# A decoder layer with 32 experts: the first gather split by expert pairs, and the end reordered

## The chip, the cores and the metric

The kernel runs on one core of a Trainium2 chip. Its engines are TensorE (PE; its weight loads are shown apart as PEld), VectorE (DVE), ScalarE (ACT), GpSimd (POOL) and SyncE (SP), which mostly issues DMAs. The metric is the device time of one launch in microseconds (us), lower is better, as the median of three runs.

## The reference

512 tokens of width 1024 go through one layer with three residual parts. The first is a mixing part (an RG-LRU branch and a pooling branch). The second is a mixture of experts: each token picks one of four groups and two of its eight experts, so 1024 rows are spread over 32 experts, each a SwiGLU of three matrices of 2 MB. The third is a per-layer input `p`, gated. The parts that the change touches:

```
u = rms_norm(h, norm_ffn_g)
xblk = rows of u that picked expert e
hidden = silu(xblk @ w_gate_e[e]) * (xblk @ w_up_e[e])
h = h + sum over the two picks of gate * (hidden @ w_down_e[e])
u = rms_norm(h, norm_ple_g)
h = h + sigmoid(u @ w_ple_gate) * (p @ w_ple)
out = rms_norm(h, final_norm_g)
```

## The kernel before, in words

The mixing part is dense and fills the first 345 us or so. Then the tokens are routed, and the experts are worked through in eight teams of four (two pairs each; pairs are numbered m from 0 to 15, `PAIRS` = 16). An expert has 64 places (`C`), and the whole expert stage is a loop over rounds, of which these inputs need one.

**Gather.** For a team a 0/1 matrix `pick` (tokens by four experts by 64 places) is made on DVE by comparing an iota with the place of each token (`make_pick`). TensorE multiplies the rows of the tokens by it. The rows are split into a high and a low rounded fp32 part, so each column group `k` (of 8) and token tile `i` (of 4) takes two products: the rows are the weights, 128 x 128, and `pick` is the moving side with 256 columns (`gather_k`, L1719; all products are recorded on the helper's line, L1507). The result lies in banks 4 to 7 and is copied to `xT` by ACT with the norm's gain (`copy_xT`). The first team's gather is done in two halves, since the last two token tiles are routed later. Its first half (32 products) follows the logits of the last tiles. Then come four fillers (`keep_busy`), `places(1)`, which counts the places of the last tiles, and twelve fillers. On DVE `find_places(1)` makes the places and the pick of those tiles, then `rows_split` makes the low part of the last tile. Then TensorE does the second half of the gather and the first gate product.

**Products of the experts.** `gate_or_up(r, n0, m, which)` does the gate (`which` 0) or the up product of a pair; the two experts of a pair are two blocks of 64 weight columns. `down` does the down product. Every fp32 product is recorded as two instructions. ACT and DVE make the hidden rows, `transpose_hidden` turns them, `scale_y` scales the result, and POOL scatters it to memory (L738).

**Weights.** SP loads the 96 matrices in the order in which they are used into nine slots (`LEAD` = 9). Load n waits until load n - 9 has been read, that is until the product that reads it has finished (`wait_expert_read`). The first loads of the round and the last down matrices come in parts, so that a product can start on a part (`part_used`, `last_part`).

**End.** After the last weights SP loads `p` and `w_ple` into a slot that has become free, and the first quarter of `w_ple_gate`. After the last scatter has landed it reads the expert rows back (`y_back`) and loads the other quarters and the final gain. TensorE turns `p` (L1854), multiplies it by `w_ple` in eight products (`ple_product`, by token tile and then by half), turns each finished row tile (`transpose_h2`, L1864), and does the gate products (`ple_gate`). ACT splits the gate's weights into a high part (`gate_high`, L1002) and copies the products of `p` out (`copy_ple`, L1008); DVE makes the low part (`gate_low`, L431), adds the expert rows (`add_choice`, L1435), and combines.

The order on every engine is written out by hand and kept by semaphores. The queues run in order: a wait holds all that is behind it on its engine.

Of the kernel before, what the change touches and what calls it, by code (L numbers as in the profile page):

```python
# [37 lines left out]
def build(nc, x, p, norm_mix_g, w_in, conv_w, conv_b, w_rg, b_rg, w_ig, b_ig, lru_lambda, w_pool, pool_scale,  # L38
# [54 lines left out]
    with ctx:  # L93
# [168 lines left out]

        def y_bank(m, h):

            return bank[h if m < PAIRS - 1 else 4 + h]
# [6 lines left out]
        last_part = [sem(f"last_part{p}") for p in range(3)]  # L272
# [4 lines left out]
        wple_in = sem("wple_in")  # L277
        const_ready = sem("const_ready")
        pool_step = sem("pool_step")
        zero_ready = sem("zero_ready")  # L280
# [91 lines left out]
        pT1_ready = sem("pT1_ready")  # L372
        pT0_ready = sem("pT0_ready")
# [52 lines left out]
        def gate_low(dve, step):  # L426
# [3 lines left out]
            for k in range(ks.start, ks.stop):  # L430
# [3 lines left out]
            ins.then_inc(pg_low_ready, 1)  # L434

        def rows_split(eng, api, i):
# [4 lines left out]
            api.tensor_tensor(rows_low(i), h1_by_k(i), rows_high(i), ALU.subtract).then_inc(rows_low_ready, 1)  # L441
# [54 lines left out]
        def _(sp):  # L496
# [24 lines left out]
            def small_loads():  # L521
# [7 lines left out]
                sp.wait_ge(zero_ready, 1)  # L529
# [47 lines left out]
            with sp.Fori(0, rounds) as r:  # L577
# [37 lines left out]
                with sp.If(n0 < final):  # L615
                    for n in range(LEAD):

                        wait_expert_read(max(range(n, 3 * NE, LEAD)))
                        if n == 0:
                            sp.wait_ge(h1_restored, r * TT + TT)  # L620
                        if n in LEFT_LAST:
# [32 lines left out]
        def _(pool):  # L654
# [16 lines left out]
            nc.gpsimd.memset(diag[:, :, :, :], 0.0).then_inc(zero_ready, 1)  # L671
# [3 lines left out]
            nc.gpsimd.iota(iota[:, :], pattern=[[1, C]], base=0, channel_multiplier=0,  # L675
# [4 lines left out]
            pool.wait_ge(const_ready, 8)  # L680
# [67 lines left out]
        def _(act):  # L748
# [207 lines left out]

            def copy_xT(at, k):
# [19 lines left out]
            with act.Fori(0, rounds) as r:  # L977
                n0 = act.snap(r * PAIRS)
                for k in range(KD):
                    copy_xT(n0 * 2, k)  # L980
                act.wait_ge(rounds_ready, 1)
                act.reg_load(rounds, rounds_i[0:1, 0:1])
                for team in range(TEAMS):
# [6 lines left out]
                    if team < TEAMS - 1:  # L990
                        act.wait_ge(gate_up_psum, n0 + (2 * team + 2))
                        for k in range(KD):
                            copy_xT(n0 * 2 + KD // 2 * (team + 1), k)
                    if team >= 1:
                        scale_y(n0, 2 * team)
                scale_y(n0, PAIRS - 1)
# [9 lines left out]
            def copy_ple(q):  # L1006
                act.wait_ge(ple_psum, q + 1)
                nc.scalar.activation(ple[:, q // 2, (q % 2) * HALF:(q % 2 + 1) * HALF], ple_bank(q)[:, :],  # L1008
                                     ACT.Copy).then_inc(ple_ready, 1)

            act.wait_ge(pT_psum, 1)
            nc.scalar.activation(pT[:, 0, :], bank[6][:, :], ACT.Copy).then_inc(pT0_ready, 1)
            gate_high(0)
# [78 lines left out]
        def _(dve):  # L1092
# [23 lines left out]
            dve.sem_inc(y_stored, 2)  # L1116
            for h in range(2):
# [9 lines left out]
            dve.wait_ge(const_ready, 8)  # L1127
# [20 lines left out]
            after(v.tensor_scalar(rcount[:, :], iota[:, 0:PAD], 1.0, None, ALU.add))  # L1148
# [796 lines left out]
```

## Time and profile before

| | us |
|---|---|
| median of three runs (lowest, highest) | 882.74 (882.72, 883.56) |
| the profiled execution | 881.89 |
| its span | 880.1 |
| busy: PE, PEld | 834.1, 523.1 |
| busy: DVE, ACT, POOL | 340.0, 270.5, 91.4 |

The span runs from the first to the last instruction of the profiled execution; the time around it is 1.8 us. TensorE is busy for 95% of the span, and the transfers of the DMA engines add up to 253.33 MB. The mean granted clock of TensorE is 0.988 of full speed. A row of the timeline gives the start, the duration, the engine, the source line, the operation with what it writes and reads, and how many equal instructions were merged; in brackets stands how long the engine was idle before it and what released it.

### The profile page before, as it was taken

To read this page: it belongs to the slowest core of one execution; us is meant where nothing else is said; L and a number is where in the kernel's file an instruction comes from. 1 tells how busy PE (TensorE), PEld (TensorE's weight loads), DVE (VectorE), ACT (ScalarE), POOL (GpSimd) and SP (SyncE) were. 2 spreads that over 40 slices of the span, in tenths; PEclk is the share of its full clock that TensorE was granted. 3 is DMA by queue.
4 is the path that set the end of the run, shared out by engine and by line. 5 is a ranking of instruction groups with operands and counts; after the bars stand their busy time and mean duration, and the time that the engine had idled before them with its cause. 6 is when DMAs were issued, how large, how long until landed. Compare 5 with 4: busy or idle time off the path is not lost.

```text
span 880.1 us, 10387 instructions
## 1 busy us (share of the span) xinstructions
PE 834.1 (95%) x4297; PEld 523.1 (59%) x4297; DVE 340.0 (39%) x484; ACT 270.5 (31%) x393; POOL 91.4 (10%) x68
## 2 busy tenths in 40 slices
PE   7999999999999999999999999989899797789996
PEld 5888888788888888536535354353353353333686
DVE  7899449962652615411020120101101202005765
ACT  7666347733332236202020200101001001000777
POOL 3436370000000003000000000000000000001000
PEclk9999999999999999999999999999899999999998
DMA  8222222211525766799999999999999999999902
GB/s 241 102 85 96 96 95 96 96 49 49 190 96 203 293 269 265 289 426 425 398 425 432 426 427 428 425 428 430 428 428 426 428 426 429 428 421 363 355 5 95
DMA packets 45192, 253.33 MB, mean 288 GB/s; under 512 B 8853, under 2 KB 9945, under 8 KB 31834
## 3 DMA queue, kind: packets, MB, share of 16 engines
q1 hardware_dynamic: 42696, 248.21, 69.5%
q0 software_dynamic: 2304, 4.20, 1.2%
q8 instruction: 34, 0.56, 0.3%
q10 hardware_dynamic: 146, 0.27, 0.1%
q14 instruction: 12, 0.10, 0.0%
HBM read 246.37 MB, written 10.49 MB: 292 GB/s over the span
## 4 chain that ended last, share of the span: by engine, by line
PE 70%; DMA 17%; SPq 5%; DVE 4%; ACT 3%; issue 2%; DVEq 0%; ACTq 0%
PE bank L1507 68%; DMA ring<-in_w_down_e_dram 14%; DMA ring<-in_w_ple_gate_dram 2%; SPq L519 1%; SPq L630 1%; DVE ring L1178 1%; DVE ring L1158 1%; PE bank L1761 1%; SPq L532 1%; DMA ring<-in_w_in_dram 1%; ACT ring_rounded L414 0%; PE bank L1864 0%; SPq L527 0%; PE bank L1580 0%; ACT ring L799 0%
## 5 line engine op out<-in xcount | busy, mean ns | idle before, releaser
L1507 PE MATMUL bank<-ring_rounded,ring_rounded 128*128 128x512 f32 (+1 forms) x696 | 244.4, 389 | 0.2 <-DVE ring_rounded L1169 0.2
L1507 PE MATMUL bank<-r_rounded,ring_rounded 128*128 128x512 f32 (+1 forms) x744 | 234.4, 389 | 0.4 <-DVE ring_rounded L1113 0.4
L1507 PEld LDWEIGHTS bank<-r_rounded,ring_rounded 128*128 128x128 f32 x744 | 138.9, 188 | 30.2 <-DVE ring_rounded L1113 0.6
L1507 PEld LDWEIGHTS bank<-ring_rounded,ring_rounded 128*128 128x128 f32 x696 | 130.5, 188 | 27.8 <-issue 0.7
L1507 PE MATMUL bank<-ring,gain 128*64 128x512 f32 x472 | 119.7, 612 | 17.4 <-issue 16.1
L1507 PE MATMUL bank<-ring,hT 128*64 128x512 f32 x400 | 111.0, 617 | 6.3 <-DMA ring<-in_w_down_e_dram 6.3
L1507 PE MATMUL bank<-ring,junk 128*64 128x512 f32 x472 | 115.5, 592 | 0.0
L1507 PEld LDWEIGHTS bank<-ring,gain 128*64 128x64 f32 x472 | 36.8, 140 | 84.2 <-issue 81.7
L974 ACT ACTIVATE r<-bank,factor 128x512 f32<-128x512 f32 x16 | 11.0, 687 | 233.0 <-PE bank L1507 233.0
L1507 PEld LDWEIGHTS bank<-ring,junk 128*64 128x64 f32 x472 | 37.9, 137 | 70.9 <-issue 70.8
L1386 DVE TENSOR_SCALAR r<-bank,factor 128x512 f32<-128x512 f32 x16 | 12.0, 751 | 154.6 <-PE bank L1507 154.6
L419 DVE TENSOR_TENSOR ring_rounded<-ring,ring_rounded 128x2048 fp32r<-128x2048 f32 x21 | 49.0, 2342 | 54.5 <-ACT ring_rounded L414 54.5
L1507 PEld LDWEIGHTS bank<-ring,hT 128*64 128x64 f32 x400 | 34.6, 142 | 52.6 <-issue 46.1
L1507 PEld LDWEIGHTS bank<-pick,r_rounded 128*128 128x128 f32 x512 | 61.9, 192 | 6.5 <-issue 5.7
L414 ACT ACTIVATE ring_rounded<-ring 128x2048 fp32r<-128x2048 f32 x28 | 53.4, 1912 | 38.1 <-DMA ring<-in_w_in_dram 12.2
L1507 PE MATMUL bank<-pick,r_rounded 128*128 128x256 f32 x512 | 63.7, 285 | 0.6 <-DVE pick L1289 0.6
L738 POOL DMA_INDIRECT expert_rows<-r,row_i x16 | 16.6, 1034 | 447.3 <-DVE r L1386 447.3
L1507 PE MATMUL bank<-ring_rounded,r_rounded 128*128 128x512 f32 (+1 forms) x152 | 57.0, 379 | 0.0
L1380 DVE SCALAR_TENSOR_TENSOR sig<-bank,factor,sig 128x512 f32<-128x512 f32 x16 | 12.0, 751 | 107.1 <-PE bank L1507 107.1
L969 ACT ACTIVATE sig<-bank,factor 128x512 f32<-128x512 f32 x16 | 11.0, 687 | 121.7 <-PE bank L1507 113.9
L1376 DVE SCALAR_TENSOR_TENSOR sig<-bank,factor,sig 128x512 f32<-128x512 f32 x16 | 12.0, 750 | 90.0 <-ACT sig L969 90.0
L1507 PE MATMUL bank<-r,hT 128*64 128x512 f32 x80 | 37.0, 617 | 4.7 <-DMA ring<-in_w_down_e_dram 4.7
(239 smaller groups left out, 775.1 us busy)
## 6 DMA issues: line engine op xcount, KB each, us to landing
ring<-in_w_up_e_dram SPq DMA_DIRECT2D x29, 2048.0 KB, 29.6
ring<-in_w_gate_e_dram SPq DMA_DIRECT2D x24, 2048.0 KB, 27.8
ring<-in_w_down_e_dram SPq DMA_DIRECT2D x22, 2048.0 KB, 31.4
ring<-in_w_in_dram SPq DMA_DIRECT2D x18, 1024.0 KB, 7.3
r<-in_w_gate_e_dram SPq DMA_DIRECT2D x5, 2048.0 KB, 25.7
r<-in_w_down_e_dram SPq DMA_DIRECT2D x4, 2048.0 KB, 33.6
ring<-in_w_down_e_dram SPq DMA_DIRECT2D x7, 1024.0 KB, 29.8
ring<-in_w_up_e_dram SPq DMA_DIRECT2D x6, 1024.0 KB, 10.8
```

What stands on the lines that cost most here:

```text
L414: nc.scalar.activation(high_half(n, h), whole_half(n, h), ACT.Copy).then_inc(high_ready, 1)
L419: api.tensor_tensor(low_half(n, h), whole_half(n, h), high_half(n, h), ALU.subtract).then_inc(low_ready[low_engine[n, h]], 1)
L519: sp.dma_start(expert_slots[n % LEAD][:, part], src[:, part]).then_inc(landed_, 16)
L532: sp.dma_start(diag[64 * odd:64 * odd + 64, :, w, 64 * odd:64 * odd + 64], src[0].rearrange("(c two) i j -> two i c j", two=2)[odd]).then_ ...
L630: sp.dma_start(wple, w_ple[0].rearrange("(k p) n -> p k n", p=P)).then_inc(wple_in, 16)
L738: nc.gpsimd.indirect_dma_start(out=y_rows, out_offset=bass.IndirectOffsetOnAxis(ap=row_i[:, m:m + 1], axis=0), in_=yrow(m), in_offset=None ...
L969: nc.scalar.activation(sig[:, :], bank[2][:, :], ACT.Sigmoid, scale=factor[:, m, 1:2]).then_inc(sig_ready, 1)
L974: nc.scalar.activation(yrow(m)[:, HALF:D], y_bank(m, 1)[:, :], ACT.Copy, scale=factor[:, m, 0:1]).then_inc(y_stored, 1)
L1376: v.scalar_tensor_tensor(out=sig[:, :], in0=bank[2][:, :], scalar=factor[:, m, 1:2], in1=sig[:, :], op0=ALU.mult, op1=ALU.mult).then_inc(g ...
L1380: v.scalar_tensor_tensor(out=sig[:, :], in0=bank[3][:, :], scalar=factor[:, m, 1:2], in1=sig[:, :], op0=ALU.mult, op1=ALU.mult).then_inc(h ...
L1386: v.tensor_scalar(yrow(m)[:, 0:HALF], y_bank(m, 0)[:, :], factor[:, m, 0:1], None, ALU.mult).then_inc(y_stored, 1)
L1507: return nc.tensor.matmul(*a, **k)
```

## The change

The first team's gather is done pair by pair. Each product of it now has 128 moving columns (two experts by 64 places) instead of 256. The first half does both pairs, the second half pair 0 only; pair 1's second half is done between the first gate product with its `gather_info` and the first up product. The pick of the last tiles is made in two pieces, the split of the last tile's low part in two halves, ACT's copies in sixteen pieces, and the places of a half in one vector step instead of two (the iota starts at 1 for that). At the end, the last two up matrices are loaded in halves, and the up product waits for the halves apart. `p` is loaded ahead of the last quarters of the down matrices, turned inside the last down product, and copied out ahead of the last `scale_y`. `w_ple` is loaded in two halves, the products of `p` go by half and then by tile, and the steps around them on ACT and DVE are reordered. Several semaphores are merged (`zero_ready` into `const_ready`, the two `pT` ones into one), with the counts changed to fit.

```diff
+        def first_bank(pair, k):
+            return bank[4 + 2 * pair + k // 4][:, k % 4 * 2 * C:(k % 4 + 1) * 2 * C]
...
-                for n in range(LEAD + 4, 3 * NE - 4):
+                for n in range(LEAD + 4, 3 * NE - 6):
                     wait_expert_read(n - LEAD)
                     load_expert(n)
+                for n in (3 * NE - 6, 3 * NE - 5):
+                    wait_expert_read(n - LEAD)
+                    load_part(n, 0, 2, last_part[3])
+                for n in (3 * NE - 6, 3 * NE - 5):
+                    load_part(n, 2, 4, slot_full[n % LEAD])
...
                     load_part(n, 0, 2, last_part[1])
+                wait_expert_read(max(range(6, 3 * NE, LEAD)))
+                sp.dma_start(p_rows, p[0, 0].rearrange("(i p) n -> p i n", p=P)).then_inc(p_in, 16)
                 for n in (3 * NE - 2, 3 * NE - 1):
                     load_part(n, 2, 3, last_part[2])
...
-                    wait_expert_read(max(range(6, 3 * NE, LEAD)))
-                    sp.dma_start(p_rows, p[0, 0].rearrange("(i p) n -> p i n", p=P)).then_inc(p_in, 16)
-                    sp.dma_start(wple, w_ple[0].rearrange("(k p) n -> p k n", p=P)).then_inc(wple_in, 16)
+                    for h in range(2):
+                        half = slice(h * HALF, (h + 1) * HALF)
+                        sp.dma_start(wple[:, :, half], w_ple[0].rearrange("(k p) n -> p k n", p=P)[:, :, half]).then_inc(wple_in[h], 16)
...
                 for k in range(KD):
-                    copy_xT(n0 * 2, k)
+                    copy_first_xT(gathered, 0, k)
                 act.wait_ge(rounds_ready, 1)
                 act.reg_load(rounds, rounds_i[0:1, 0:1])
+                for k in range(KD):
+                    copy_first_xT(gathered, 1, k)
...
+                act.wait_ge(pT_psum, r + 1)
+                nc.scalar.activation(pT[:, 0, :], bank[6][:, :], ACT.Copy).then_inc(pT_ready, 1)
                 scale_y(n0, PAIRS - 1)
...
+            copy_ple(0)
+            copy_ple(1)
+            gate_high(0)
+            copy_ple(2)
+            copy_ple(3)
             after(nc.scalar.activation(std[:, 2 * TT:2 * TT + 1], eps[:, :], ACT.Sqrt))
-            for q in range(4):
+            for q in range(4, 2 * TT - 1):
                 copy_ple(q)
             copy_h2T(0)
-            copy_ple(4)
             gate_high(1)
-            for q in range(5, 2 * TT):
-                copy_ple(q)
+            copy_ple(2 * TT - 1)
...
             find_places(1)
+            make_pick(0, slice(2, TT), 0, 2)
             dve.wait_ge(rows_low_ready, TT - 1)
-            rows_split(dve, v, TT - 1)
+            rows_split(dve, v, TT - 1, slice(0, KD // 2))
+            rows_split(dve, v, TT - 1, slice(KD // 2, KD))
...
+            make_pick(0, slice(2, TT), 2, TEAM)
...
+                    if team == 0:
+                        dve.wait_ge(xT_psum, r * GATHERED + KD)
                     if team < TEAMS - 1:
                         make_pick(team + 1)
...
-            gate_low(dve, 0)
+            gate_low(dve, 0, 0, 1)
             add_y(0)
+            gate_low(dve, 0, 1, 3)
             split_h2(0)
+            gate_low(dve, 0, 3, 4)
             add_y(1)
...
+            def gather_first(pair, k, i, parts=(rows_high, rows_low), stop=False):
+                for part in parts:
+                    ins = mm(first_bank(pair, k), part(i)[:, k, :],
+                             pick[:, i, 2 * pair:2 * pair + 2, :].rearrange("p e c -> p (e c)"),
+                             start=(i == 0 and k % 4 == 0 and part is rows_high), stop=(stop and k % 4 == 3 and part is rows_low))
+                return ins
...
+            def transpose_p(r):
+                pe.wait_ge(p_in, r * 16 + 16)
+                for i in range(TT):
+                    for k in range(KP):
+                        ins = nc.tensor.transpose(bank[6 + k][:, i * P:(i + 1) * P], p_rows[:, i, k * P:(k + 1) * P], ident[:, :])
+                ins.then_inc(pT_psum, 1)
...
                 for k in range(KF):
+                    if (m, k) == (PAIRS - 1, 2):
+                        transpose_p(r)
...
-                for k in range(KD):
-                    for i in range(2):
-                        gather_k(bank[4 + k // 2], k, i, start=(i == 0 and k % 2 == 0), stop=False)
-                keep_busy(4)
+                for pair in range(2):
+                    for k in range(KD):
+                        for i in range(2):
+                            gather_first(pair, k, i)
                 places(1)
                 keep_busy(12)
...
                 for k in range(KD):
-                    gather_k(bank[4 + k // 2], k, TT - 2, start=False, stop=False)
-                    gather_k(bank[4 + k // 2], k, TT - 1, (rows_high,), start=False, stop=False)
-                pe.wait_ge(rows_low_ready, TT)
+                    gather_first(0, k, TT - 2)
+                    gather_first(0, k, TT - 1, (rows_high,))
                 for k in range(KD):
-                    ins = gather_k(bank[4 + k // 2], k, TT - 1, (rows_low,), start=False, stop=(k % 2 == 1))
-                    if k % 2 == 1:
-                        ins.then_inc(xT_psum, 1)
+                    if k % 4 == 0:
+                        pe.wait_ge(rows_low_ready, TT + k // 4)
+                    ins = gather_first(0, k, TT - 1, (rows_low,), stop=True)
+                    if k % 4 == 3:
+                        ins.then_inc(xT_psum, 2)
                 pe.wait_ge(rounds_ready, 1)
-                gate_or_up(r, n0, 0, 0)
+                gate_or_up(r, n0, x0, 0, 0)
...
                 gather_info(0)
                 gather_info(1)
-                gate_or_up(r, n0, 0, 1)
+                pe.wait_ge(pick_ready, r * (TEAMS + 2) + 3)
+                for k in range(KD):
+                    gather_first(1, k, TT - 2)
+                    ins = gather_first(1, k, TT - 1, stop=True)
+                    if k % 4 == 3:
+                        ins.then_inc(xT_psum, 2)
+                gate_or_up(r, n0, x0, 0, 1)
...
-            for q in range(6):
+            for q in range(2 * TT - 1):
                 ple_product(q)
             transpose_h2(0)
-            ple_product(6)
-            ple_product(7)
+            ple_product(2 * TT - 1)
```

## Rows read from the trace of the kernel before

**Rows 1.** Busy us (instructions) by engine in stretches; clock, DMA share, GB/s.

```profile
360.00:364.00 4.00, 4.00 (x20) 1.35 (x20) 0.68 (x3) 2.54 (x7) 0.00 (x0) 1.00 0.16 35
376.00:432.00 56.00, 56.00 (x346) 29.84 (x344) 6.66 (x12) 5.42 (x11) 1.18 (x1) 1.00 1.01 426
432.00:440.00 8.00, 8.00 (x40) 2.89 (x38) 1.36 (x2) 0.69 (x1) 0.97 (x1) 1.00 0.92 344
440.00:800.00 360.00, 330.71 (x1830) 145.87 (x1828) 50.14 (x86) 35.36 (x73) 11.58 (x12) 0.98 1.01 427
```

**Rows 2.** The chain of work that ended last: start, duration, what.

```profile
404.79 29.70 PE bank L1507 x191
434.50 0.68 PE bank L1761 x4
...
523.17 31.41 DMA ring<-in_w_down_e_dram
```

**Rows 3.** Timeline of the first gather, from the last logits to the first gate product.

```profile
348.59 0.52 PEld L1507 LDWEIGHTS bank<-fold,hT 100*128 100x128 f32 x4 [0.79 <-ACT hT L947]
...
349.26 4.08 PE L1507 MATMUL bank<-pick,r_rounded 128*128 128x256 f32 x32
...
354.36 0.19 PE L1507 MATMUL bank<-routed_bf,before 128*128 128x32 bf16 x1 [0.78 <-DVE routed_bf L1272]
...
354.64 0.83 PE L1507 MATMUL bank<-before,ones 128*128 128x128 bf16 x12
354.83 0.22 DVE L1279 SCALAR_TENSOR_TENSOR sig<-bank,sig 128x64 f32<-128x64 f32 x1 [0.24 <-PE bank L1507]
...
355.09 0.23 DVE L1282 TENSOR_SCALAR place<-sig 128x64 f32<-128x64 f32 x1
355.35 0.69 DVE L1289 TENSOR_TENSOR pick<-iota,place 128x512 fp32r<-128x512 f32 x1
355.96 2.13 DVE L441 TENSOR_TENSOR r_rounded<-r,r_rounded 128x1024 fp32r<-128x1024 f32 x1
356.10 3.89 PEld L1507 LDWEIGHTS bank<-pick,r_rounded 128*128 128x128 f32 x32 [0.80 <-DVE pick L1289]
...
359.51 1.57 ACT L960 ACTIVATE gain<-bank,gain_col 128x256 f32<-128x256 f32 x4 [3.34 <-PE bank L1507]
...
360.12 3.65 PE L1507 MATMUL bank<-ring,gain 128*64 128x512 f32 x16
```

**Rows 4.** Weight loads of all gathers, from the groups by line: busy us, mean ns.

```profile
L1507 PEld LDWEIGHTS bank<-pick,r_rounded 128*128 128x128 f32 x512 | 61.9, 192 | 6.5 <-issue 5.7 <-DVE pick L1289 0.8
```

**Rows 5.** Timeline of SP's queue: the load issued when a down product ends.

```profile
434.54 0.33 SPq L512 DMA_DIRECT2D ring<-in_w_gate_e_dram  x1
```

**Rows 6.** Timeline of the end: last up and down products, then the per-layer input.

```profile
786.80 3.65 PE L1507 MATMUL bank<-ring,gain 128*64 128x512 f32 x16 [1.88 <-issue]
...
802.39 7.04 PE L1507 MATMUL bank<-ring,sig 128*64 128x512 f32 x32
...
811.52 10.88 PE L1507 MATMUL bank<-ring 128*128 128x512 f32 x24 [1.06 <-DMA ring<-in_w_ple_dram]
...
825.26 1.23 DVE L1435 TENSOR_TENSOR r<-ring 128x1024 f32<-128x1024 f32 x1 [0.47 <-DMA ring<-expert_rows]
826.62 1.23 DVE L1435 TENSOR_TENSOR r<-r,ring 128x1024 f32<-128x1024 f32 x1
...
828.40 1.04 PE L1864 MATMUL bank<-ident,r 128*128 128x128 f32 x8
```

**Rows 7.** Three late loads by source line: issue (last two times), then time to landing.

```profile
L519 SPq DMA_DIRECT2D ring<-in_w_down_e_dram x1: 328/328/328, 775.2 to 775.2; - x1
...
DMA to landing us min/median/max: 26.4/26.4/26.4
...
L519 SPq DMA_DIRECT2D ring<-in_w_down_e_dram x1: 4216/4216/4216, 783.7 to 783.7; - x1
...
DMA to landing us min/median/max: 23.0/23.0/23.0
...
L629 SPq DMA_DIRECT2D ring<-in_p_dram x1: 1537/1537/1537, 788.6 to 788.6; - x1
...
DMA to landing us min/median/max: 19.5/19.5/19.5
```

More of the change, by code:

```diff
@@ L271, in build @@
         gain_in = sem("gain_in")
-        last_part = [sem(f"last_part{p}") for p in range(3)]
+        last_part = [sem(f"last_part{p}") for p in range(4)]
         part_used = sem("part_used")
@@ L276, in build @@
         p_in = sem("p_in")
-        wple_in = sem("wple_in")
+        wple_in = [sem(f"wple_in{h}") for h in range(2)]
         const_ready = sem("const_ready")
         pool_step = sem("pool_step")
-        zero_ready = sem("zero_ready")
         vec_psum = sem("vec_psum")
@@ L424, in build, with gate_low @@
         gate_steps = [(h, slice(k, k + KD // 2)) for h in range(2) for k in (0, KD // 2)]
-        def gate_low(dve, step):
+        def gate_low(dve, step, first=0, last=KD // 2):
             h, ks = gate_steps[step]
             dve.wait_ge(pg_high_ready, step + 1)
-            for k in range(ks.start, ks.stop):
+            for k in range(ks.start + first, ks.start + last):
                 ins = nc.vector.scalar_tensor_tensor(out=gate_part("low", h)[:, k, :], in0=gate_part("whole", h)[:, k, :],
@@ L955, in _, with copy_first_xT @@
             nc.scalar.activation(t4[:, 7, :], t4[:, 6, :], ACT.Exp).then_inc(eexp_ready, 1)
+            def copy_first_xT(at, pair, k):
+                act.wait_ge(xT_psum, at + (pair * KD // 2 + 2 * (k // 4) + 2))
+                experts = slice(pair * 2 * C, (pair + 1) * 2 * C)
+                nc.scalar.activation(xT(k)[:, experts], first_bank(pair, k), ACT.Copy,
+                                     scale=gain_col[:, k:k + 1]).then_inc(xT_ready, 1)
             def copy_xT(at, k):
@@ L1147, in _ @@
                                    op0=ALU.mult, op1=ALU.add).then_inc(decay_ready, 1)
-            after(v.tensor_scalar(rcount[:, :], iota[:, 0:PAD], 1.0, None, ALU.add))
-            v.reciprocal(rcount[:, :], rcount[:, :]).then_inc(prm_ready, 1)
+            v.reciprocal(rcount[:, :], iota[:, 0:PAD]).then_inc(prm_ready, 1)
             dve.wait_ge(diag_high_ready, 1)
@@ L1278, in find_places, with make_pick @@
                 dve.wait_ge(routed_ready, 2 * half + 2)
-                after(v.scalar_tensor_tensor(out=cand[:, at, :],
+                after(v.scalar_tensor_tensor(out=place[:, 0:NE, at].rearrange("p e i -> p i e"),
                                              in0=bank[2][:, 2 * half * NE:2 * (half + 1) * NE].rearrange("p (i e) -> p i e", i=2),
                                              scalar=1.0, in1=routed[:, at, :], op0=ALU.add, op1=ALU.mult))
-                after(v.tensor_scalar(place[:, 0:NE, at].rearrange("p e i -> p i e"), cand[:, at, :], -1.0, None, ALU.add))
-                make_pick(0, at)
-            def make_pick(team, at=slice(0, TT)):
+            def make_pick(team, at=slice(0, TT), first=0, last=TEAM):
                 n = at.stop - at.start
-                where = place[:, TEAM * team:TEAM * (team + 1), at].rearrange("p e i -> p i e")
-                v.tensor_tensor(pick[:, at, :, :], iota[:, :].unsqueeze(1).unsqueeze(1).to_broadcast([P, n, TEAM, C]),
-                                where.unsqueeze(3).to_broadcast([P, n, TEAM, C]), ALU.is_equal).then_inc(pick_ready, 1)
+                where = place[:, TEAM * team + first:TEAM * team + last, at].rearrange("p e i -> p i e")
+                v.tensor_tensor(pick[:, at, first:last, :],
+                                iota[:, :].unsqueeze(1).unsqueeze(1).to_broadcast([P, n, last - first, C]),
+                                where.unsqueeze(3).to_broadcast([P, n, last - first, C]), ALU.is_equal).then_inc(pick_ready, 1)
             for t, (kind, c) in enumerate(tiles):
@@ L1711, in wait_landed, with gate_or_up @@
                 pe.wait_ge(slot_full[n % LEAD], r * round_ + first)
-            def gate_or_up(r, n0, m, which, midway=None):
+            def gate_or_up(r, n0, x0, m, which, midway=None):
                 experts = (2 * m, 2 * m + 1)
-                for e in experts:
-                    wait_landed(r, load_of[which, e])
+                halved = (which, m) == (1, PAIRS - 1)
+                if halved:
+                    pe.wait_ge(last_part[3], r * 32 + 32)
+                else:
+                    for e in experts:
+                        wait_landed(r, load_of[which, e])
                 if which == 0 and m >= 1:
@@ L1722, in gate_or_up @@
                 for k in range(KD):
-                    if which == 0 and m % 2 == 0:
-                        pe.wait_ge(xT_ready, n0 * 4 + (4 * m + k + 1))
+                    if halved and k == KD // 2:
+                        for e in experts:
+                            wait_landed(r, load_of[which, e])
+                    if which == 0 and (m % 2 == 0 or m == 1):
+                        pe.wait_ge(xT_ready, x0 + ((0, KD)[m] if m < 2 else 4 * m + KD) + k + 1)
                     for e in experts:
@@ L1826, in _ @@
                     if team >= 2:
[L1827 removed]
+                        team_info(n0, x0, team)
                         transpose_hidden(n0, 2 * team - 1)
[L1829 removed]
+                    gate_or_up(r, n0, x0, 2 * team, 0)
                     if last:
```

98 lines of the change are left out of this document (49 added, 49 removed).

## The prediction, made before the changed kernel was run

> **What bounds the kernel now.** I read the load stretches first, then the order of time around the first gather, then the end. From 440 to 800 us the DMA engines run at 427 GB/s with a busy share of 1.01 while TensorE is idle for 29 of 360 us: the expert weights bound that stretch [rows 1]. Before it they don't. At 360 to 364 us only 35 GB/s move, because all nine slots are full and SP may refill one only when the first gate product has been read. From 376 to 432 us TensorE is busy for 56.00 of 56 us, and at 432 to 440 us the load rate falls to 344 GB/s: the load issued at 434.54 waits for the down product with which TensorE's piece of the chain ends at 434.5, and the queue has run thin by then [rows 1, 2, 5]. So up to about 434.5 us TensorE's own order of work sets when weights can be asked for. After that the queue stays full, TensorE catches up and from 523 us waits for landings [rows 2]. **The rule for the sum:** what TensorE loses or gains between the first gather and 434.5 us is lost or gained at the end. It can't be made up at 427 GB/s.
>
> **The first gather: price of a narrow product.** Now each half of the gather has 32 products of 256 columns. The weight loads of one half take 3.89 us and a single load 0.192 us, so they follow each other every (3.89 - 0.19)/31 = 0.12 us [rows 3, 4]. After the change there are twice as many products, each of 128 columns, each with its own load of 128 weight columns. No row shows a rounded fp32 product that narrow. Bounds: the twelve bf16 fillers of 128 columns take 0.83 us, 0.069 us each; two passes, which a plain fp32 product takes (the two logits products are four instructions, 0.11 us apart), are 0.22 us. The nearest row is the logits product: fp32 weights of 128 columns, only 36 moving columns, and still (0.52 - 0.19)/3 = 0.11 us from load to load [rows 3]. Moving 36 columns instead of 256 saves hardly anything, so the load of the weights sets that pace, and I take 0.11 us. The gather then costs twice its loads: splitting it doesn't halve it.
>
> The Trainium skill ("TensorE: Matmul & The Clock Gate", section "LDWEIGHTS (loading the stationary operand)") says that a weight load takes as long as it has columns at 1.2 GHz, whatever the contraction; 128 columns would be an estimated 0.107 us. The logits row agrees at 0.11, and by that rule the time below would be 887.3 instead of 887.6.
>
> **Gather, step by step.**
> - First half: it starts at 349.26 as now (the logits stand before it, and its pick is ready earlier). 64 x 0.11 = 7.0 us, plus 0.1 to change over, to 356.4. Now 32 x 0.12 = 3.8 us end at 353.1, and TensorE then idles 0.78 us for the routing, so places(1) starts at 354.36 [rows 3]. It is queued behind the gather and starts 2.0 us late. The slack covers 5.1 of the 7.1 us.
> - places(1) to the second half: 356.10 - 354.36 = 1.74 us now. One vector step goes (0.23 + 0.02 us). The pick on the path covers two experts instead of four: 0.69 us becomes between 0.35 and 0.69; I take 0.40. So 1.74 - 0.25 - 0.29 = 1.20, and the second half starts at 357.6, 1.5 us late.
> - Second half, pair 0: 32 x 0.11 + 0.2 = 3.7 us against 360.12 - 356.10 = 4.02 now. The low part of the last rows (2.13 us on DVE, in two halves) is ready at 358.7 and 359.8, before TensorE's first need at 360.2, so that split gains nothing. ACT's sixteen smaller copies run ahead of the gate product as eight do now. gate(0,0) starts at 361.3 instead of 360.12: **+1.2 us**.
> - Second half, pair 1: 32 x 0.11 + 0.1 = **+3.6 us**, new on TensorE between gate(0,0) with its info products and up(0,0). Behind it stand all later products, and at 434.5 the load that they release.
> - At nothing: the remaining pick, the copies of pair 1, the wait of DVE before the next team's pick and with it make_hidden(0), which gate(1,0) needs, all lie beside up(0,0), two groups of 16 like the one of 3.65 us at 360.12; without that cover the eight copies (1.57 us for four now) would cost up to 3 us [rows 3]. The constants (an iota from 1, one vector step less at the start) lie beside the first tiles' other work: 0, and -0.2 at most, by the like step at 355.09.
>
> Sum at 434.5 us: +4.8 us. With 0.12 us a product it is 6.1. If the dip at 432 to 440 us were other traffic alone, the queue would absorb what it lost, 8 x (1 - 344/427) = 1.6 us, leaving 3.2.
>
> **The end.** Halving the last up matrices lets TensorE start that product without its 1.88 us of idleness [rows 6]. But the last down product, now 802.39, then waits for its first halves, which land at 775.2 + 26.4 = 801.6 [rows 6, 7]: 0.8 us earlier is all that is left. The per-layer input is put ahead of the last four quarters in the same queue. The last quarter lands at 783.7 + 23.0 = 806.7 now, p at 788.6 + 19.5 = 808.1; in the new order the last quarter takes the place at 808.1, since the bytes are the same. Its part of the product is 7.04/4 = 1.8 us, to 809.9, against 802.39 + 7.04 = 809.4: +0.5. The transposes of p, about 1 us, fit between 805.1 and that landing, where the wait hides them; without it they would cost 1 us. SP issues p before the quarters and w_ple in two pieces; the queue is filled 20 us ahead, so this delays no landing otherwise.
>
> The products of p start at 811.52 now after 1.06 us of waiting for w_ple [rows 6]. Half of it is enough then, and the store of the last rows (0.75 us after 809.9) becomes the later condition: about 810.8, a gain of 0.7, and 0.2 more where copies no longer stand behind the gate split on ACT. TensorE would reach the transposes of the second row tile (828.40) 0.9 us sooner. That tile needs the expert rows: DVE waits for them, and its second add ends at 826.62 + 1.23 = 827.85 [rows 6]. They are read back after the last scatter, which follows the last down product, so they come 0.5 us later: 828.4. What was saved is waited for there. I count **+0.1 us**, with bounds -0.9 (the rows are not late) and +0.6 (nothing is saved).
>
> **Sum.** +4.8 + 0.1 = +4.9 us. The profiled execution took 881.89 us (span 880.1), and becomes 886.8. The median of the runs is 0.85 us above it, and the prediction is for the median: 882.74 + 4.9 = 887.6. Its own range is 882.74 + 3.2 - 0.9 = 885.0 to 882.74 + 6.1 + 0.6 = 889.4.
>
> **Rivals.**
> - A: a narrow product at 0.069 us. First half 4.4 us, done before the routing; second half from 355.6; the low halves at 356.6 and 357.7 are then the later condition; gate(0,0) at 358.2, -1.9. Pair 1 adds 2.3. +0.4 at 434.5 us: 883.2. For it: the bf16 fillers. Against it: the logits row. The same page of the Trainium skill, section "Back-to-back issue gap", has 81 ns for a stream of 128-column products; by an estimate with it 883.9.
> - F, faster: as A, but the queue at 434.5 us doesn't depend on the late issue, so that the refill starting 1.9 us earlier counts and pair 1's products are hidden by loads in the queue: 882.74 - 1.9 + 0.1 = 880.9. It decides from about 0.08 us a product downwards and if the 344 GB/s is the scatter of rows running there. For it: that scatter does run; against it, the same logits row and TensorE's 56.00 of 56 us.
> - C: a narrow rounded product runs as two full passes, 0.22 us. First half 14.1 us, places(1) at 363.5, gate(0,0) +11.8, pair 1 +7.1: 901.7. Only the plain fp32 rows speak for it; the 256-column products show one pass.
>
> **Chances.** Forecast 0.67, A 0.13, F 0.15, C 0.05. Runs tell 0.2% (1.8 us) from no change. F is faster, A within it, forecast and C slower: 0.15, 0.13, 0.72. Leaving out C and the outer edges, the range is 880.6 to 889.4.
>
> **What would show it.** In the changed profile the 64 products of the first half take about 7 us and places(1) starts near 356.4; gate(0,0) starts near 361.3; up(0,0) starts about 5 us later than now; the dip in the load rate after 430 us grows by 4 to 5 us. At the end the last down product waits for its last quarter, and the second row tile's transposes wait for DVE. A spacing below 0.08 us, or a gate(0,0) before 360, makes the forecast wrong; a spacing of 0.11 with an unchanged dip makes the rule for the sum wrong.

## The result, and the profile after

The changed kernel takes 889.16 us (median of five runs, 888.83 to 889.62) against 882.74 (882.58 to 883.56) for the kernel before: 6.4 us more, a ratio of 1.0076 with a 95% interval of 1.0065 to 1.0087. Its profiled execution took 889.46 us, with a span of 887.7.

One caution for every row below. The first gather doesn't start at the same time in every profiled execution: at 349.26 us in the kernel before, at 349.76 after, at 348.74 to 350.11 in the experiments. The work ahead of it is the same, so I compare distances from that start, and times between medians.

The stretches after (the view of [rows 1], same columns):

```profile
376.00:432.00 56.00, 56.00 (x342) 29.09 (x339) 8.16 (x14) 6.29 (x13) 1.18 (x1) 1.00 0.96 398
432.00:440.00 8.00, 8.00 (x42) 3.19 (x41) 0.00 (x0) 0.00 (x0) 0.00 (x0) 1.00 0.95 406
440.00:448.00 8.00, 8.00 (x40) 3.06 (x40) 1.36 (x2) 0.69 (x2) 0.97 (x1) 1.00 0.86 331
446.00:800.00 354.00, 328.04 (x1810) 144.46 (x1808) 46.28 (x84) 35.40 (x73) 11.59 (x12) 0.97 1.01 427
```

TensorE is busy for all of 376 to 448 us. The dip in the load rate is still there, but it has moved to 440 us, and from 376 to 432 us only 398 GB/s move instead of 426. What is missing there lies at 376 to 380 us (145 GB/s) and at 388 to 392 us (305). From 446 us on the rate is 427 GB/s, as it is before.

The first gather, TensorE's timeline (the view of [rows 3]):

```profile
349.73 7.22 PEld L1541 LDWEIGHTS bank<-pick,r_rounded 128*128 128x128 f32 x64
349.76 7.34 PE L1541 MATMUL bank<-pick,r_rounded 128*128 128x128 f32 x64
356.94 0.19 PE L1541 MATMUL bank<-routed_bf,before 128*128 128x32 bf16 x1
...
357.42 0.27 DVE L1305 SCALAR_TENSOR_TENSOR place<-bank,sig 128x64 f32<-128x64 f32 x1 [2.32 <-PE bank L1541]
...
358.21 3.79 PE L1541 MATMUL bank<-pick,r_rounded 128*128 128x128 f32 x32
...
362.01 3.65 PE L1541 MATMUL bank<-ring,gain 128*64 128x512 f32 x16
...
369.91 3.79 PE L1541 MATMUL bank<-pick,r_rounded 128*128 128x128 f32 x32
...
373.62 1.94 PE L1541 MATMUL bank<-ring,gain 128*64 128x512 f32 x8
...
440.13 0.75 PE L1819 MATMUL bank<-ident,sig 128*128 128x128 f32 x4
```

The 64 weight loads of the first half take 7.22 us, one every 0.11 us. places(1) starts at 356.94 without idle time, and it is VectorE that now waits for TensorE, for 2.32 us. Pair 1's second half (3.79 us) stands between the info products and the first up product. The view ends inside that up product. The turn of hidden rows with which the chain of [rows 2] goes on at 434.50 (its row in TensorE's timeline starts at 434.43) starts at 440.13 here: 90.37 us behind the gather's start instead of 85.17, so 5.2 us late.

The end, TensorE's timeline (the view of [rows 6]):

```profile
790.73 3.65 PE L1541 MATMUL bank<-ring,gain 128*64 128x512 f32 x16
...
807.84 3.65 PE L1541 MATMUL bank<-ring,sig 128*64 128x512 f32 x16 [1.33 <-DMA ring<-in_w_down_e_dram]
811.43 1.10 PE L1788 MATMUL bank<-ident,ring 128*128 128x128 f32 x8
...
814.99 1.94 PE L1541 MATMUL bank<-ring,sig 128*64 128x512 f32 x8 [0.60 <-DMA ring<-in_w_down_e_dram]
818.05 12.25 PE L1541 MATMUL bank<-ring 128*128 128x512 f32 x28 [1.12 <-DVE r L1415]
830.14 1.05 PE L1925 MATMUL bank<-ident,r 128*128 128x128 f32 x8
...
835.86 1.16 PE L1925 MATMUL bank<-ident,r 128*128 128x128 f32 x8 [0.95 <-DVE r L1467]
```

The 1.88 us of idleness ahead of the last up product are gone. In their place stand 1.33 us ahead of the last down product and 0.60 us ahead of its last quarter, both for landings; 28 products of the per-layer input instead of 24 run ahead of the first row tile's turn; and the second row tile's turn waits for VectorE. It comes 486.10 us behind the gather's start instead of 479.14, 7.0 us late: 5.2 from the gather and 1.8 from the end.

### The profile page after: what moved, and what is told of

The parts are those of the page before. It is cut to its first block, busy times and chain, and to the rows that moved or that the text cites. A ratio compares the mean times of both kernels' runs of the same rounds, so it can differ in the third digit from the quotient of the medians.

```text
span 887.7 us, 10534 instructions
## 1 busy us (share of the span) xinstructions
PE 842.9 (95%) x4357; PEld 530.4 (60%) x4357; DVE 340.4 (38%) x484; ACT 272.6 (31%) x401; POOL 92.1 (10%) x68
## 4 chain that ended last, share of the span: by engine, by line
PE 76%; DMA 16%; DVE 2%; SPq 2%; issue 2%; ACT 2%; DVEq 0%; ACTq 0%
PE bank L1541 74%; DMA ring<-in_w_down_e_dram 16%; SPq L525 2%; PE bank L1819 1%; PE bank L1925 0%; PE bank L1614 0%; DVE r L1467 0%; DMA gain<-in_norm_mix_g_dram 0%; DVE ring_rounded L1139 0%; SPq L623 0%; ACT r_rounded L785 0%; PE bank L1554 0%; ACT ring_rounded L418 0%; DVE r L1131 0%; DVE r L1258 0%
## 5 line engine op out<-in xcount | busy, mean ns | idle before, releaser
L1541 PE MATMUL bank<-ring,gain 128*64 128x512 f32 x472 | 121.5, 616 | 13.7 <-issue 12.4
L1541 PEld LDWEIGHTS bank<-pick,r_rounded 128*128 128x128 f32 x576 | 68.7, 192 | 6.0 <-issue 5.7
L1541 PE MATMUL bank<-pick,r_rounded 128*128 128x256 f32 (+1 forms) x576 | 70.5, 283 | 0.1
```

The source lines that it names most:

```text
L1541: return nc.tensor.matmul(*a, **k)
```

## The experiments

The theory: the gather costs 5 us because a product's pace is set by the weights that it loads and not by the columns that it moves, and because what TensorE loses ahead of 434.5 us is never made up; the end costs a further microsecond. Each run is timed against the kernel before on the same chip (882.58, 882.73 or 882.20 us there).

**The gather alone, and the end alone.** One run is the changed kernel with the old end, the other the changed kernel with the old wide gather; both keep the place step of one instruction.

```diff
...
-                    if (m, k) == (PAIRS - 1, 2):
-                        transpose_p(r)
...
```

> The changed kernel with its end put back as it was: the gather split alone. Theory G (the narrow products cost TensorE 0.112 us each, and TensorE's loss up to the load at 434.5 us comes out at the end): 5.2 us over the kernel before, 887.9, with the first up product about 5 us late and the load after down(1) issued near 440. Rival T (the end costs most of the 6.4 us): 3 us or less over the kernel before, 885.7 or below.

Measured 887.64 us (ratio 1.0068, 1.0051 to 1.0085): +5.1.

```diff
...
-                            gather_first(pair, k, i)
...
+                        gather_k(bank[4 + k // 2], k, i, start=(i == 0 and k % 2 == 0), stop=False)
...
```

> The changed kernel with the gather as it was: the end reordered (and the places in one step). Theory G with the prediction's end: 882.6, within 0.3 us of the kernel before. Rival T: 3.5 us or more over it, 886.2. In between, 1.0 to 1.8 us over it, if the late last quarter delays the last scatter by more than the 0.5 us that the prediction had (the profile of the changed kernel has the last down product's end 1.6 us later than the load stream before it).

Measured 883.85 us (ratio 1.0016, 1.0007 to 1.0025): +1.3. The two add up to 6.3 of the 6.4 us, so the parts hardly touch each other. Both cost time.

**The pace of a narrow product.** In the kernel before, 24 fillers of the last team gave way to six runs of eight rounded fp32 products of several shapes; their results are not used.

```diff
+                for cols, moved in ((P, flow[:, 0, :]), (P, flow[:, 0:2, :]), (P, flow[:, 0:4, :]), (P, flow[:, 0, 0:64]),
+                                    (64, flow[:, 0, :]), (32, flow[:, 0, :])):
...
+                    for k in range(8):
+                        mm(bank[7][0:cols, 0:width], still[:, k, 0:cols], moved, start=True, stop=True)
```

> The kernel before with the first fillers of the last team replaced by six runs of eight rounded fp32 products each: 128 weight columns with 128, 256, 512 and 64 moving columns, then 64 and 32 weight columns with 128 moving ones. A measurement of the spacing, not of the time. Theory W (the weight load sets the pace of a narrow product): 0.11 us at 128 and at 64 moving columns, 0.12 at 256, 0.23 at 512, and with 64 and 32 weight columns and 128 moving ones 0.07 or less. Rival M (the moving side or a fixed cost of a rounded fp32 product sets it): 0.11 us with 128 moving columns whatever the weights, and less than 0.11 with 64 moving ones.

Groups by line and form (contraction * weight columns, then partitions x moving columns; busy us, mean ns of one). A run of eight is busy for seven spacings and one product, so a spacing is (busy - mean)/7, to about 0.01 us:

```profile
L1507 PE MATMUL bank<-r_rounded,r_rounded 128*128 128x512 f32 x8 | 2.0, 391 | 0.0
L1507 PE MATMUL bank<-r_rounded,r_rounded 128*128 128x256 f32 x8 | 1.2, 289 | 0.0
L1507 PE MATMUL bank<-r_rounded,r_rounded 128*128 128x128 f32 x8 | 1.1, 282 | 0.0
L1507 PE MATMUL bank<-r_rounded,r_rounded 128*128 128x64 f32 x8 | 1.0, 266 | 0.0
L1507 PE MATMUL bank<-r_rounded,r_rounded 128*64 128x128 f32 x8 | 0.7, 227 | 0.0
...
L1507 PE MATMUL bank<-r_rounded,r_rounded 128*32 128x128 f32 x8 | 0.6, 223 | 0.0
```

With 128 weight columns the spacing is 0.23 us at 512 moving columns, 0.13 at 256, 0.12 at 128 and 0.11 at 64. Halving the moving columns from 256 saves about a tenth. With 128 moving columns, 64 weight columns instead of 128 bring the spacing down from 0.12 to 0.07 us, and 32 to 0.05. So a product of 128 weight and 128 moving columns is paid at its weights' price, and the split gather at nearly twice the price of the wide one.

**The same loss without the gather, early and late.** The kernel before with 88 fillers, once behind the first gate product, once in the fifth team.

```diff
                 gate_or_up(r, n0, 0, 0)
+                keep_busy(88)
```

> The kernel before with 88 filler products (128x128, bf16, into a bank that nobody reads) on TensorE right behind the first gate product: by the 24 that take 1.51 us and the 12 that take 0.83, about 5.2 us, as much as the changed gather adds up to the first refill. Theory T (what TensorE loses up to the first refills at 434.5 us comes out at the end, whatever it lost it with): 887.8 us (887.3 to 888.3). Rival X (the changed gather costs by something else, its copies or its picks, and a mere pause is taken up by the slack of the stages behind): 882.7 to 884.5.

Measured 887.70 us (ratio 1.0054, 1.0037 to 1.0071): +5.0.

```diff
+                    if team == 4:
+                        keep_busy(88, 7)
```

> The same 88 fillers, 5.2 us, but in the stage in which the transfers run at 427 GB/s throughout (the fifth team's gate products, some 560 us). Theory T: hidden, since TensorE waits for transfers there anyway (330.71 us busy of 360) and the loads already issued reach over the pause: 882.7 to 883.3 us. Rival Y (every microsecond of TensorE counts, wherever it stands): 887.8.

Measured 882.84 us (ratio 1.0004, 0.9994 to 1.0014): +0.1. The fillers (timelines of the early and the late run), and the stretches of [rows 1] in the early one:

```profile
367.68 5.09 PE L1507 MATMUL bank<-before,ones 128*128 128x128 bf16 x88
```

```profile
376.00:432.00 56.00, 56.00 (x342) 29.09 (x339) 7.52 (x14) 5.42 (x11) 1.18 (x1) 1.00 0.96 396
...
440.00:448.00 8.00, 8.00 (x40) 3.06 (x40) 1.36 (x2) 0.69 (x1) 0.97 (x1) 1.00 0.86 324
```

```profile
572.36 5.09 PE L1507 MATMUL bank<-before,ones 128*128 128x128 bf16 x88
```

The pause is 5.09 us both times. Early it costs 5.0 us and leaves the same dips as the changed gather (396 and 324 GB/s against 398 and 331); late it costs nothing that can be measured. So TensorE's time ahead of the refills counts, whatever fills it, and this later time doesn't. Most of the late pause stands in time that was lost anyway. In the kernel before, TensorE idles 2.91 us ahead of the same up product, whose first 16 instructions then take 5.35 us; with the pause ahead of them they take 3.65, at a granted clock (the third figure from the end of a row of stretches) that didn't fall. The stretch of 20 us around it, in the kernel before and in the late run:

```profile
560.00:580.00 20.00, 17.09 (x100) 6.66 (x98) 3.71 (x8) 1.37 (x2) 0.97 (x1) 0.91 1.00 424
```

```profile
560.00:580.00 20.00, 18.77 (x180) 10.35 (x178) 3.71 (x8) 1.38 (x2) 0.97 (x1) 1.00 1.01 426
```

The pair doesn't show where between the two places the border lies, nor how long a pause the later stretch takes up where TensorE isn't idle.

**Pair 1's whole gather behind the first gate product.** The changed kernel with the 32 products of pair 1's first half moved to its second half. That shortens the way to the first gate product and leaves TensorE the same products to do ahead of 434.5 us, but it idles where it waits for the routing.

```diff
-                for pair in range(2):
-                    for k in range(KD):
-                        for i in range(2):
-                            gather_first(pair, k, i)
+                for k in range(KD):
+                    for i in range(2):
+                        gather_first(0, k, i)
...
-                    gather_first(1, k, TT - 2)
+                    for i in range(TT - 1):
+                        gather_first(1, k, i)
```

> The changed kernel with pair 1's products of the first two token tiles moved behind the first gate product: the first half has 32 narrow products instead of 64, places(1) isn't late, and the refill of the slots starts earlier, but TensorE has the same number of products before 434.5 us and loses the shelter of the routing's wait. Theory G (TensorE's sum up to that load decides): gate(0,0) 2.1 us earlier than in the changed kernel, up(0,0) 1.5 us later, and the time 1.5 us above the changed kernel, 890.7. Rival R (the start of the refill decides): 2.1 us below it, 887.1.

Measured 894.95 us (ratio 1.0126, 1.0105 to 1.0147): +12.4, 6.0 more than the changed kernel, which neither theory had. Not all executions were so long: two of the six took 890.85 and 890.98 us, next to theory G's 890.7, at a mean granted clock of 0.985 and 0.989, and the other four 894.44 to 896.05 us at 0.978 to 0.983. The profiled one is of the four. Its stretches:

```profile
353.00:355.30 2.30, 0.96 (x11) 0.83 (x11) 2.03 (x12) 0.00 (x0) 0.00 (x0) 1.00 1.03 431
...
357.00:360.00 3.00, 3.00 (x16) 3.00 (x15) 2.81 (x10) 0.02 (x1) 0.00 (x0) 0.50 0.68 279
360.00:364.00 4.00, 4.00 (x20) 3.88 (x21) 1.33 (x5) 1.04 (x5) 0.00 (x0) 0.50 0.00 0
```

```profile
356.71 7.07 PE L1541 MATMUL bank<-pick,r_rounded 128*128 128x128 f32 x32
```

From 353 to 355.3 us TensorE is busy for 0.96 of 2.30 us, and from 357 to 364 us its granted clock (0.50) is at the lower of its two levels, 1.2 instead of 2.4 GHz. The 32 products of the second half take 7.07 us instead of 3.79. So I ran it again with 24 fillers in the gap:

```diff
+                keep_busy(24)
                 places(1)
                 keep_busy(12)
```

> The run in which pair 1's products of tiles 0 and 1 stood behind the first gate products, with 24 filler products put into the gap that they had left ahead of places(1). Theory C (that run lost its extra time to TensorE's clock, which stood at 0.50 from 357 to 364 us after the gap, and not to the order): the granted clock stays at 1.00 through the second half of the gather, and the time is that of the changed kernel plus some 1.5 us, 890.7 us (889.5 to 891.5), against 894.95 without the fillers. Theory O (the order itself costs it, by copies or picks that come late): 894 to 896, and the clock may be anything.

```profile
357.00:360.00 3.00, 2.99 (x24) 2.27 (x24) 2.73 (x14) 1.48 (x6) 0.00 (x0) 1.00 0.24 98
```

Measured 890.55 us (ratio 1.0094, 1.0078 to 1.0109): +8.4, 4.0 less than without the fillers, with the clock at 1.00 from 348 to 440 us. The clock was the cause. The order itself gains nothing either: the turn of hidden rows starts 91.86 us behind the gather's start, 1.5 later than in the changed kernel, as theory G had it.

**What in the end costs 1.3 us.** Five kernels, all with the wide gather and the place step of one instruction. First, the input p in its old place with the rest of the new end; and p in its new place with nothing else of it.

```diff
...
-                    if (m, k) == (PAIRS - 1, 2):
-                        transpose_p(r)
...
             pe.wait_ge(xT_ready, rounds * (2 * GATHERED))
+            transpose_p()
...
```

> The kernel before with the new end, but with the per-layer input where it was: loaded after the last quarters of the down matrices and turned after the last down products. Halved up matrices, the per-layer matrix in halves and its products by half stay, and so does the place step of one instruction. Theory P (the per-layer input's place ahead of the last quarters is what the end costs; the halves gain): the last quarter lands about 1.2 us earlier than in the run of the end alone (0.5 MB at 427 GB/s), down(15) has no gap ahead of its last quarter, and up(15) keeps its start without idle time: 881.9 us (881.4 to 882.7). Theory S (the end costs because a scatter now runs beside the last quarters, or by the new order of the products, wherever the per-layer input stands): 883.5 to 884.2, as the run of the end alone (883.85).

Measured 882.95 us (ratio 1.0000, 0.9991 to 1.0009).

```diff
...
-                for n in (3 * NE - 6, 3 * NE - 5):
-                    wait_expert_read(n - LEAD)
-                    load_part(n, 0, 2, last_part[3])
...
-            for q in range(2 * TT - 1):
...
+            for q in range(6):
                 ple_product(q)
...
```

> The kernel before with the per-layer input loaded ahead of the last quarters and turned inside the last down products, and nothing else of the end: the last up matrices whole, the per-layer matrix in one load, its products in the old order (the place step of one instruction stays). Theory P: the whole cost of the end without the gain of the halves: 884.1 us (883.6 to 884.8). Theory S: 882.5 (882.2 to 883.0), since halves and orders are as before.

Measured 882.32 us (ratio 0.9994, 0.9985 to 1.0003). Theory P falls: p ahead of the last quarters costs nothing by itself. Theory S, the rest of the end by itself, doesn't hold as it stood either, since the first of the two is not measurably slower. Only the two together cost a time that the runs can tell. VectorE's and TensorE's rows around the first two row tiles in the run of the end alone say why:

```profile
812.45 12.26 PE L1533 MATMUL bank<-ring 128*128 128x512 f32 x28 [1.12 <-DVE r L1411]
824.54 1.05 PE L1911 MATMUL bank<-ident,r 128*128 128x128 f32 x8
...
825.86 1.29 DVE L1137 TENSOR_TENSOR r_rounded<-bank,ring_rounded 128x512 fp32r<-128x512 f32 x2 [2.09 <-ACT ring_rounded L785]
827.06 0.74 DVE L435 SCALAR_TENSOR_TENSOR ring_rounded<-ring,ple_gain_col,ring_rounded 128x512 fp32r<-128x512 f32 x1
827.72 1.22 DVE L1459 TENSOR_TENSOR r<-ring 128x1024 f32<-128x1024 f32 x1
...
830.25 1.16 PE L1911 MATMUL bank<-ident,r 128*128 128x128 f32 x8 [0.92 <-DVE r L1459]
```

The products of p start late, because the last down product ends late: its last quarter lands behind p in the queue, and TensorE still waits 0.44 us for it after the turn of p. Then 28 of them instead of 24 stand ahead of the first tile's turn (12.26 against 10.88 us in [rows 6]), VectorE splits that tile late, and puts 0.74 us of low parts ahead of the second tile's sum. That sum no longer waits for the expert rows, as it did in [rows 6]: they are there, and VectorE is late. So two more runs undo that order, one on the end alone and one on the end with p last:

```diff
...
+            add_y(1)
             gate_low(dve, 0, 3, 4)
-            add_y(1)
...
-            for q in range(2 * TT - 1):
+            for q in range(6):
                 ple_product(q)
             transpose_h2(0)
...
```

> The run of the end alone (883.85), its order around the first two rows changed as in the run with the input last: 6 products ahead of the first turn, the last quarter of the low parts behind the second row's sums. Theory Q: 0.7 to 0.9 us less than 883.85, 883.1 us (882.8 to 883.4); what stays over the kernel before is the last down products' later end (their turn of the input, 1.05 us, and the wait for the last quarter). Rival N: 883.85.

Measured 882.70 us (ratio 1.0002, 0.9993 to 1.0011).

> The new end with the per-layer input last, as in the run of 882.95, and two orders changed: 6 of the 8 per-layer products (not 7) ahead of the first turn of the rows, and the last quarter of the first gate weights' low parts behind the second row's sums on VectorE. Theory Q (what the end costs is TensorE's and VectorE's order around the first two rows: 28 products ahead of the first turn where there were 24, 1.4 us, and 0.74 us of VectorE ahead of the second row's sum): 882.1 us (881.6 to 882.7). Rival N (that order costs nothing; it is covered by the rows' return): 882.9 as without it.

Measured 881.75 us (ratio 0.9992, 0.9983 to 1.0002).

A last run tries what follows from all of it: the first of these two with the last up matrices whole, and with the products of p no longer held by the store of the last pair's outputs.

```diff
...
                     if (m, k) == (PAIRS - 1, 2):
+                        pe.wait_ge(y_stored, n0 * 2 + 2 * PAIRS)
                         transpose_p(r)
...
-            pe.wait_ge(y_stored, rounds * NE + 2)
...
```

> A candidate: wide gather and one place step; per-layer input ahead of the last quarters and turned inside the last down products; the per-layer matrix in halves and its products by half; last up matrices whole; 6 products ahead of the first turn; and the per-layer products no longer wait for the last pair's outputs to be scaled (they write other banks), so that they can start some 1.1 us earlier, right behind the last down products. Theory Q: TensorE has no idle time to speak of from there to the end, so the start counts: 881.8 us (881.2 to 882.5). Rival B (bounded by the rows' return through memory, whose transfers stand behind the per-layer gate's weights): 882.4 to 882.9.

Measured 881.58 us (ratio 0.9993, 0.9984 to 1.0002). The row that it was made for, TensorE's products of p:

```profile
810.89 10.57 PE L1529 MATMUL bank<-ring 128*128 128x512 f32 x24
```

They start without idle time. All three go as theory Q had it in direction; the intervals of single pairs overlap, so it rests on the traces as much as on the times. One landmark puts them side by side: the distance from the first gather's start to the second row tile's turn, each read from two timeline rows, beside the difference of the medians.

| kernel | distance, us | against before | time against before |
|---|---|---|---|
| before | 479.14 | | |
| after | 486.10 | +6.96 | +6.42 |
| gather alone | 484.36 | +5.22 | +5.06 |
| pause early | 484.42 | +5.28 | +4.97 |
| pause late | 479.21 | +0.07 | +0.11 |
| pair 1 later | 491.76 | +12.62 | +12.37 |
| pair 1 later, fillers | 487.52 | +8.38 | +8.35 |
| end alone | 480.56 | +1.42 | +1.27 |
| p last | 479.42 | +0.28 | +0.22 |
| p early only | 478.94 | -0.20 | -0.41 |
| end, old order | 479.48 | +0.34 | +0.50 |
| p last, old order | 478.86 | -0.28 | -0.45 |
| products sooner | 478.30 | -0.84 | -0.62 |

The landmark and the time agree within 0.6 us everywhere, so what an edit does has been decided by that row. Undoing the order gives back 1.1 us on the end alone and 0.6 on the end with p last by the landmark, 0.8 and 0.7 by the times. The place step of one instruction has a share in the last six rows: in all six kernels the turn of hidden rows starts 84.96 or 84.97 us behind the gather's start, against 85.17 before. With these 0.2 us set apart, the landmark gives 1.6 us for the end alone, 0.5 for p last and nothing for p early. The two last kernels are some 7 us faster than the changed one; that they beat the kernel before, by 0.5 and 0.6 us, is likely by the landmark but not settled by their intervals, and 0.2 of it goes with the place step.

## Why the prediction was right or wrong

The forecast was 887.6 us and the time 889.16. The sign and the mechanism of the larger term, the gather, came as predicted. The smaller term, the end, had its mechanism wrong. The sum was short by 1.5 us, 0.3 in the gather and 1.2 at the end.

- **The price of a narrow product** (0.11 us): measured at 0.11 over 64 products. Rivals A, F and C fall with it. By the rule of the Trainium skill that the prediction names ("TensorE: Matmul & The Clock Gate", section "LDWEIGHTS (loading the stationary operand)") it would be 0.107 us, and the products measured agree at 0.11. From 64 to 32 weight columns hardly anything is saved (0.7 and 0.6 us for eight); what sets the pace there was not tried. The figure of the same page of the Trainium skill, section "Back-to-back issue gap", 81 ns at 128 columns, is not what these products show.
- **The steps of the gather**, less the 0.5 us by which that execution began later: places(1) at 356.4 (predicted 356.4), the second half at 357.7 (357.6), gate(0,0) at 361.5 (361.3), pair 1 3.7 us from its start to the first up product (3.6). The sum at 434.5 us was 5.2 instead of 4.8: each step is about 0.1 longer than its forecast.
- **The rule for the sum** held one for one: +5.2 at that point became +5.1 us in the gather alone, and a pause of 5.09 us ahead of that point cost 5.0. The same pause at 572 us was absorbed.
- **The dip in the load rate** was to grow by 4 to 5 us after 430 us, and this sign failed. At 427 GB/s, 1.6 us of transfers are missing from 432 to 448 us before and 2.2 after. Another 3.8 us are missing after from 376 to 432 us, in the two gaps at 376 and 388 us. So the refills come late from the first ones on, and not only the one at 434.5.
- **The end, +0.1 with bounds of -0.9 and +0.6**: this is the step that failed. The term measured +1.3, outside its bounds. Step by step, in the run of the end alone and with its 0.43 us of later start taken off: the last down product starts 0.4 us earlier (0.8 predicted), at 801.97. The turn of p is 1.09 us and hidden as predicted, since TensorE still waits for the last quarter behind it. But it gets that quarter at 808.96 (808.1 predicted), and the product ends 1.5 us late at 810.9 (0.5 predicted). The products of p were to start 0.7 us earlier and start 0.5 us later, behind the store of the last outputs. And the second tile was to wait for the expert rows, half a microsecond late; those were not late. What was late was the first tile's turn, behind four products more, and VectorE's piece of low parts ahead of the second sum. The prediction names the new order of the products and of VectorE nowhere in its sum: that is what it left out, and undoing it gives most of the cost back (0.8 of the 1.3 us by the times).
- **The halved up matrices** do remove 1.88 us of idleness, as predicted, and most of it comes back as a wait for the next landing (1.24 us ahead of the last down product in the run with p last).

What stays open: why the last quarter lands still later than the p ahead of it explains. With p early and whole up matrices it lands 1.2 us later than before, which are p's bytes; with halved up matrices too, about 2.2. In that run the scatter of the pair before is issued earlier and so overlaps the last quarters more. That the scatter is the cause was not tried.

## What to carry to other kernels

Before a product is split along its moving side, look at what its weights cost: if the load of the weights sets the pace, two halves cost nearly twice the whole, and an order that they make possible must be worth that. Find the point up to which an engine's time decides when transfers start; ahead of it each microsecond of that engine counts in full, and behind it several may count for nothing. At a tail that is one chain over four engines, cost every instruction that changes its place in a queue, not only the one that the edit is about: neither half of this end cost a measurable time alone.

## What the runs showed of the hardware

- Eight rounded fp32 products with 128 weight columns take 1.0 us when 64 columns move, 1.1 at 128, 1.2 at 256 and 2.0 at 512. With 64 or 32 weight columns and 128 moving ones they take 0.7 and 0.6.
- TensorE's granted clock fell to 0.50 after a gap in which it was busy for 0.96 of 2.30 us, and stayed there while the engine was busy for 3.00 of 3.00 and 4.00 of 4.00 us; with fillers in the gap it stayed at 1.00 and the time is 4.0 us shorter. In the kernel before, an idle time of 0.78 us at the same place [rows 3] goes with a clock of 1.00. The Trainium skill ("TensorE: Matmul & The Clock Gate", section "What's actually happening") says that the clock is either full or half, by how busy the engine has lately been; the rows here show those two levels.
